# Two of eight contraction steps of a conditioning sum moved from VectorE to TensorE

**Profile.** How to read it: one execution, slowest core, us unless ns; L and a number is a source line. 1 busy time by engine, 2 the same in 40 slices (tenths; PEclk the granted TensorE clock), 3 DMA queues, 4 the chain that set the end, 5 groups by cost and what they waited for, 6 DMA issues and landing times.

```text
span 943.6 us, 12484 instructions
## 1 busy us (share of the span) xinstructions
PE 867.6 (92%) x4443; PEld 702.4 (74%) x4443; DVE 661.4 (70%) x1026; ACT 459.6 (49%) x657; POOL 301.2 (32%) x175
## 2 busy tenths in 40 slices
PE   4899999999999999999999799799999999999940
PEld 3677677887778877787777688788888888888830
DVE  4747636394445645473385858769999999999958
ACT  1244544524453264614447221347867867867610
POOL 0025353453647635566635242520000000000034
PEclk9999999999999999999999899699999999999985
DMA  9926355265644546338535604899999999999643
GB/s 299 348 108 207 93 194 193 90 174 165 215 140 112 167 156 233 111 92 275 181 134 201 230 1 165 309 390 382 397 399 400 397 399 400 399 398 398 263 173 139
DMA packets 133431, 224.71 MB, mean 238 GB/s; under 512 B 6788, under 2 KB 68600, under 8 KB 133132
## 3 DMA queue, kind: packets, MB, share of 16 engines
q1 hardware_dynamic: 126332, 198.99, 60.5%
q10 hardware_dynamic: 4752, 16.78, 4.5%
q0 software_dynamic: 2304, 8.39, 2.4%
HBM read 209.16 MB, written 23.17 MB: 246 GB/s over the span
## 4 chain that ended last, share of the span: by engine, by line
PE 59%; DVE 17%; issue 11%; POOL 7%; SPq 3%; ACT 2%; DMA 2%; DVEq 0%; POOLq 0%; ACTq 0%
PE sc_both L922 6%; PE sc_both L924 6%; PE sc_both L923 6%; PE pj_both L671 5%; PE pj_both L673 4%; PE pj_both L672 4%; PE bank L954 3%; PE bank L956 3%; PE bank L955 3%; DVE arena L1326 2%; POOL arena L1747 2%; DVE best L1324 2%; DVE w_lo L1596 2%; POOL wlo L1727 2%; PE bank L765 2%
## 5 line engine op out<-in xcount | busy, mean ns | idle before, releaser
L1727 POOL TENSOR_TENSOR wlo<-arena,whi 128x1024 fp32r<-128x1024 f32 x64 | 154.6, 2420 | 259.8 <-ACT whi L1012 244.1
L671 PE MATMUL pj_both<-h_hi,whi 128*128 128x512 f32 x448 | 180.1, 402 | 3.1 <-POOL wlo L1727 2.1
L673 PE MATMUL pj_both<-h_hi,wlo 128*128 128x512 f32 x448 | 174.8, 390 | 0.0
L672 PE MATMUL pj_both<-h_lo,whi 128*128 128x512 f32 x448 | 174.6, 390 | 0.0
L1596 DVE TENSOR_TENSOR w_lo<-arena,w_hi_u 128x1024 fp32r<-128x1024 f32 x96 | 120.9, 1307 | 1.8 <-ACT w_hi_u L1151 1.8
L1596 DVE TENSOR_TENSOR w_lo<-arena,w_hi_g 128x1024 fp32r<-128x1024 f32 x96 | 112.1, 1217 | 3.0 <-ACT w_hi_g L1151 3.0
L671 PEld LDWEIGHTS pj_both<-h_hi,whi 128*128 128x128 f32 x448 | 84.1, 188 | 24.7 <-issue 6.5
L1825 POOL DMA_INDIRECT arena<-y_slots,slot_i x8 | 8.8, 1105 | 290.5 <-DMA y_slots<-soft 288.7
L924 PE MATMUL sc_both<-w_lo,hs_hi 128*128 128x512 f32 x256 | 100.0, 390 | 0.0
L1151 ACT ACTIVATE w_hi_g<-arena 128x1024 fp32r<-128x1024 f32 x96 | 95.2, 1055 | 7.7 <-DVE most_i L1552 7.6
L1151 ACT ACTIVATE w_hi_u<-arena 128x1024 fp32r<-128x1024 f32 x96 | 95.3, 1055 | 4.9 <-DVE soft L1616 3.4
(11 more groups left out here) (234 smaller groups left out, 1696.0 us busy)
## 6 DMA issues: line engine op xcount, KB each, us to landing
arena<-in_w_exp_down SPq DMA_DIRECT2D x16, 2048.0 KB, 15.6
arena<-in_w_exp_gate SPq DMA_DIRECT2D x16, 2048.0 KB, 16.8
arena<-in_w_exp_up SPq DMA_DIRECT2D x16, 2048.0 KB, 16.2
arena<-in_w_ada SPq DMA_DIRECT2D x48, 512.0 KB, 5.5
arena<-in_w_merge_gate SPq DMA_DIRECT2D x32, 512.0 KB, 3.9
arena<-in_w_in SPq DMA_DIRECT2D x28, 512.0 KB, 4.4
arena<-row_bias SPq DMA_DIRECT2D x16, 640.0 KB, 5.7
x_slots<-in_x SPq DMA_DIRECT2D x16, 512.0 KB, 4.9
```

The source lines that it names most:

```text
L671: pe.matmul(ps[:], whi[:, slot, k, :], h_hi[:, k, :], start=(k == 0), stop=False)
L672: pe.matmul(ps[:], whi[:, slot, k, :], h_lo[:, k, :], start=False, stop=False)
L673: mm = pe.matmul(ps[:], wlo[:, slot, k, :], h_hi[:, k, :], start=False, stop=(k == KC - 1))
L1727: pool.tensor_tensor(wlo[:, slot], raw[:, slot], whi[:, slot].bitcast(F32), ALU.subtract).then_inc(lo_r, 1)
```

**Timings so far.**

- median of 3 runs: 943.83 us (943.3 to 944.01)
- the profiled execution's own time: 945.41 us
- its span: 943.6 us
- TensorE busy (matmul): 867.6 us, 92%
- VectorE busy: 661.4 us, 70%
- ScalarE busy: 459.6 us, 49%
- GpSimd busy: 301.2 us, 32%
- mean granted TensorE clock: 0.966

**Computes.**

```python
ada = (c @ w_ada[l] + b_ada[l])[:, None, :]
sh1, sc1, g1, sh2, sc2, g2 = jnp.split(ada, N_ADA, axis=-1)

h = x * (1.0 + sc1) + sh1
proj = h @ w_in[l]
q, k, v, qi, ki, wi, fl = jnp.split(proj, split_at, axis=-1)
...
```

**Patch.** For the second block, steps 4 and 5 are no longer part of VectorE's sum. TensorE multiplies their weights directly by the columns of `c`, 2 x 4 x 2 = 16 products of one column each, into the same PSUM columns, and the products of VectorE's sum with ones are accumulated on top of them. VectorE sums the six steps 0, 1, 2, 3, 6, 7. Of the 12 dummy products 4 stay, behind the direct ones and into another bank. SyncE's wait before the loads that reuse the weight buffer is now for the columns, since TensorE reads that buffer too.

```diff
@@ SyncE @@
-            sp.wait_ge(ada1_s, 2 * KC)
+            sp.wait_ge(ada1_c, 2)
             ada_load(2, 0)
@@ TensorE @@
+            def ada1_direct(b, ks):
+
+                first, stop = BLOCKS[b]
+                pe.wait_ge(ada1_in[b][ks[0] // 2], 32)
+                for m in range(2):
+                    for c in range(stop - first):
+                        col = KC * m + first + c
+                        for k in ks:
+                            pe.matmul(sc_ps[1][:, col:col + 1], ada1_w[b][:, k, m, P * c:P * c + P], cols[:, k:k + 1],
+                                      start=(k == ks[0] and m == 0 and c == 0), stop=False)
+
             def ada1_columns(b):
 
                 first, stop = BLOCKS[b]
-                pe.wait_ge(ada1_s, KC * (b + 1))
+                pe.wait_ge(ada1_s, KC + (KC - 2) * b)
                 for m in range(2):
                     for c in range(stop - first):
                         col = KC * m + first + c
                         at = P * ((stop - first) * m + c)
-                        mm = pe.matmul(sc_ps[1][:, col:col + 1], ada_sum[b][:, at:at + P], ones[:, 0:1], start=True, stop=True)
+                        mm = pe.matmul(sc_ps[1][:, col:col + 1], ada_sum[b][:, at:at + P], ones[:, 0:1], start=(b == 0), stop=(b == 0 or (m == 1 and c == stop - first - 1)))
                 mm.then_inc(ada1_c, 1)
...
                 if i == CH0 - 1:
-                    for j in range(12):
-                        pe.matmul(sc_ps[1][:, 2 * P:3 * P], ones[:], ones[:], start=True, stop=True)
+                    ada1_direct(1, (4, 5))
+                    for j in range(4):
+                        pe.matmul(banks[7][:, 0:P], ones[:], ones[:], start=True, stop=True)
                     ada1_columns(1)
@@ VectorE @@
             def ada1_part(b, ks):
-                for k in ks:
+                for j, k in enumerate(ks):
                     dve.wait_ge(ada1_in[b][k // 2], 32)
                     w = ada1_w[b][:, k].rearrange("p m n -> p (m n)")
                     if k:
-                        dve.wait_ge(ada1_s, KC * b + k)
+                        dve.wait_ge(ada1_s, KC * b + j)
...
-            ada1_part(1, range(KC))
+            ada1_part(1, (0, 1, 2, 3, 6, 7))
             ada1_of(1)
```

**Effect.** About level: a run takes 0.31% more time than it did.

| | before, run beside it | changed |
|---|---|---|
| median | 944.65 us (943.3 to 947.22, 8 runs) | 947.11 us (945.99 to 951.39, 8 runs) |
| ratio of the times | | 1.0031, 95% interval 1.0017 to 1.0044 |
| profiled execution, its own time and span | 945.41 us, 943.6 us | 945.99 us, 944.2 us |
| TensorE busy | 867.6 us | 868.1 us |
| VectorE busy | 661.4 us | 658.7 us |

The changed kernel is slower by 0.31%, which is 2.9 us (1.6 to 4.2 by the interval); the medians of the table are 2.5 us apart. The profiled executions show only 0.6 us of it between their spans: that of the changed kernel was the shortest of its eight runs (945.99 us), while that of before was above its kernel's median.

The account below looks back on a forecast made before the run. Where the change acts, the prediction took the kernel as bound by a transfer, then VectorE, then TensorE. The path terms summed to 0, and 0.4 us likely net for the clock gave 944.2 us, range 942.0 to 946.2.

Parts of the forecast that it names:

- Step 1: VectorE's second sum: last loads land at 39.0 us, two steps end at 41.8 as before; 2.8 us not on path.
- Step 2: TensorE before the columns: direct products 3.9 us to 40.4, eight dummy records 0.95 us to 41.3, before 41.8.
- Step 3: TensorE's clock around the columns: one-column products are weak activity, the fall may come earlier, 0 to 2.5 us more.
- that clock term: Dummies and columns slowed by an earlier clock fall: 0 to 2.5 us more, 0.4 us taken as likely net.
- The other side: Unbroken TensorE work holds full clock, about 1.8 us come back: 942.0 us; faster by over 0.2% given 0.13.

**Why the prediction was wrong.**

The change moved two of VectorE's eight steps of the second conditioning sum to TensorE as 16 one-column products. Forecast were 944.2 us, in a range of 942.0 to 946.2, and most likely no change beyond 0.2%; measured were 947.11 us beside 944.65 for the kernel before, a ratio of 1.0031 (1.0017 to 1.0044), so slower by 2.9 us (2.5 between the medians).

**Main cause.** The one-column products let TensorE's clock fall from 2.4 to 1.2 GHz earlier, while the columns (the eight products that sum over the partitions) are still to be made. In the profiled execution the granted clock fell at about 41.3 us instead of 44.1 and stayed low for 6.8 us instead of 3.4; the columns took 3.58 us instead of 1.95, and VectorE could read them at 45.28 us instead of 43.79. With 128 columns in place of one in the direct products, written to an unused bank, the same length of TensorE work in front of the columns cost nothing: ratio 0.9994 (0.9981 to 1.0008), 944.18 us against 947.74 for the changed kernel beside it. The reverse also holds: in the kernel before, with no other change, dummies of one column in place of 128 made the columns take 3.57 us and the kernel slower, ratio 1.0011 (1.0002 to 1.0021).

**Step 1, VectorE's sum ends no earlier: right.** The prediction placed the last loads at 39.0 us and the end of the sum at 41.8, since steps 6 and 7 wait for them. VectorE waited 3.19 us, began at 38.94 and ended at 41.61, against 41.75 before. With the six steps but no direct products at all the kernel took 0.9997 (0.9982 to 1.0011) of the time before. The 2.8 us taken off VectorE were never on the path.

**Step 2, the products fit in front of the end of the sum: right in one execution and wrong in another.** The direct products took 3.63 us (3.9 forecast) and the four dummies 1.14, and the columns started at 41.67 us. But the step left out that the 2.47 us of idle time before the columns could take up a delay. In a second profiled execution of the same kernel, of 950.6 us, an earlier product ran 5.16 instead of 3.68 us under a low clock, the direct products began at 38.44 instead of 36.73, and the columns began at 43.80, two microseconds behind the sum. With six steps on VectorE and twelve wide dummies, after an equally slow product (5.38 us), they began at 42.00. The used-up idle time alone is not what costs in the median, though: the wide direct products and 22 wide dummies use it up too, and those kernels were not slower (0.9994 and 0.9984).

**Step 3, weak activity, so that the fall comes earlier: right in kind.** It was named as the way in which time would be lost, at "0 to 2.5 us more".

**The step that failed is the size of that clock term.** Of its 0 to 2.5 us the sum took only 0.4 as the likely net, which made "within 0.2%" the likeliest outcome, and even the upper end of the range, 946.2, is only 2.4 us above the 943.83 that the sum started from. The measured loss is 2.9 us (1.6 to 4.2). Another 0.8 us of the distance to the forecast is the starting value: the kernel before measured 944.65 beside the changed one. What was under-sized is how much work lies under the low clock. In the kernel before the low stretch was 3.4 us long (44.1 to 47.5), behind the columns. In the changed kernel it was 6.8 us in one execution (41.3 to 48.1) and 10.2 in the slower one (41.9 to 52.1), over the columns and the products behind them, in the slower one over the dummies too. At half the clock that is, by estimate from these lengths, 1.7 and 3.4 us more TensorE work time lost. The columns alone took 1.6 us longer (3.58 - 1.95), and the product behind the second block started 1.33 us late (51.10 against 49.77), in the slower execution 4.22 us late (53.99), its late columns included. How long the low stretch is differs from execution to execution; the forecast was read from one trace of one execution.

**The other side, "unbroken work holds the full clock": wrong as stated.** Unbroken records do not hold it. Moved earlier between dense products, the direct products still brought a fall to 0.50 right behind themselves, at about 38.3 us. There it met query products, whose delay was in part hidden behind VectorE's sum: the columns started 1.3 us behind the sum but took only 1.84 us, no second fall followed, and the ratio was 0.9989 (0.9971 to 1.0007). Wide products up to the columns did hold it: with 22 wide dummies in place of 12 in the kernel before the clock stayed at 1.00 from 30 to 60 us, ratio 0.9984 (0.9972 to 0.9996).

The Trainium skill, "TensorE: Matmul & The Clock Gate", section "What's actually happening", says that the gate sets its ratio by how busy the engine has been recently, with 1.2 and 2.4 GHz as the two states. The two levels agree with the granted 0.50 and 1.00 here. In these runs the busy share of the records did not tell when the clock would fall: in the changed kernel it was 1.00 in every microsecond from 36 to 41 us, and the clock fell at about 41.3.

**What stays open.** How the 2.9 us divide between the slowed columns, the slowed products behind them and the late start of the slower executions was not measured by itself. Why the narrow dummies cost less (1.0011) than the narrow direct products (1.0031) is open too. They leave 2.15 us of idle time in front of the columns, which can take up a late start, but in their one profiled execution the clock was low for as long (40.9 to 51.2 us) as in the slower one of the changed kernel. The later release of the weight buffer (the reloads are issued at 45.28 us instead of 43.58) was not tried alone. With the wide direct products it comes at 43.98 us, so that run does not test it; in the slower execution of the changed kernel, where it comes at 47.24 us, TensorE is not idle for longer up to 400 us than in the kernel before. And each kernel was traced in only one or two executions, whose time behind the second block differs by up to 3.4 us whatever was changed.

**What to carry to other kernels.**

Before moving steps off an engine, look up what the last step waits for: if it is a transfer, a shorter sum ends at the same time. Do not rely on one-column products to keep TensorE's clock up, even where the rows show the engine full, and keep them away from a product that others wait for; a wait in front of such a product is better filled with wide products. And take the size of a clock effect from several executions: where it lands, and how long it lasts, differed here between two traces of one kernel by more than the whole effect.

**What the runs showed of the hardware.**

A one-column f32 product and a 128-column one take nearly the same time here, 3.63 and 3.73 us for 32 records, with weight loads as full in both, but only the first makes the clock fall ahead of the columns. At the low clock one-column products take nearly twice as long as well: 16 records took 3.58 us instead of 1.95. A product group behind the same 2.41 us of idle time took 3.68 us in some executions and 5.16 to 5.38 in others, with the granted clock at 1.00 or at 0.50; the code up to there is the same in all of them. The slow variant went with a time of 950.6 us in the changed kernel, and with 941.41 us where twelve wide dummies stood in front of the columns.
